# Mixture of experts in pairs: where on TensorE the result rows are spread and the next rows are turned

## The chip, the core and the metric

One core of one Trainium2 chip runs the whole program in one launch. The metric is device time in microseconds, from runs of the whole program; lower is better. One execution was recorded with the hardware profiler, and all rows below are from that execution.

## What is computed

The reference is one layer of a hybrid diffusion backbone over 384 tokens (128 prompt tokens and 256 latent tokens) of width 1024: a modulated norm, one input projection, two groups of heads scanned in both directions, an output projection, and then a mixture of 32 experts. The change touches only the mixture, which for token rows `t`, already normed, is

```
comb = gate weight of each token for each expert    (2 of 32 are not zero)
a = t @ w_gate[e];  u = t @ w_up[e]                 (1024 -> 512)
act = silu(a) * u * comb[:, e]
out += act @ w_down[e]                              (512 -> 1024)
x = x + gt2 * out                                   (gt2: one row for prompt, one for latent tokens)
y = rmsnorm(x) * final_norm_w
```

## The kernel before

The projections and the scans take the first part of the span. The experts start at 749 us of the profiled execution. They are worked off in 16 pairs (`NPAIR`), two experts side by side: expert `e` of a pair uses 64 columns of the array, so that a pair has 128 slots for tokens. A pair needs six weight matrices of 2 MB each, gate, up and down for both experts, all in float32. Each matrix has one buffer (`ring_a` gate, `ring_b` up, `mix` and `kv` down, these two in halves), and a buffer can be loaded for the next pair only when this pair's products have read it.

- **SP** (L494 to L501) issues the loads of pair `i` in a fixed order: gate when `gate_mm` says that the gate products of pair `i - 1` are done, up on `up_mm`, and the two halves of down on `down_mm`.
- **GpSimd** (L585 to L591) gathers the 128 token rows of the next pair into `xg` as soon as the rows of the current one have been turned (`xgt_mm`).
- **TensorE** (`expert_pair`, L1013): gate products (32 matmuls), up products (32), both on L1020; `turn_rows(i + 1)` on L1010, 8 transposes of the next pair's token rows into banks 0 and 1; 4 transposes of this pair's activations into bank 4 (L1027); the down products (32 matmuls, L1036) into banks 5 and 6; then `spread` (L1045): 6 matmuls with a one-hot matrix `sel_t`, which bring the pair's 128 result rows `e_y` back to their places among the 384 tokens. The six go in turn to banks 7 and 4, and each waits (`acc_added`) until VectorE has added what stood in its bank before. In the trace a float32 matmul of spread counts as two records.
- **ScalarE** (L1333): `e_silu` of the gate products, then `turned_half(i + 1)` (waits for `xgt_mm`, copies half of the turned rows out of bank 1), then the copy of the turned activations out of bank 4 (waits for `at_mm`, gives `at_ready`).
- **VectorE** (L1775): `sel_t` and half of the pair's `gt2` rows behind the gate products; then `e_act` (silu times up times gate weight, L1784, gives `hact_ready`), its half of the turned rows, the rest of the `gt2` rows, two reads of banks 5 and 6 into `e_y` (`evict`, L1791), and six additions of a spread bank to the running sum `y_acc` (L1800, printed as `x_ssd`).

Fifteen pairs run in a hardware loop on each engine; the last stands behind it. At the end ScalarE squares and sums the three blocks of 128 tokens (L1356) as soon as their additions are done, VectorE scales them (L1818), and SP stores them.

Of the kernel before, what the change touches and what calls it, by code (L numbers as in the profile page):

```python
# [5 lines left out]
P = 128  # L6
# [4 lines left out]
TT = TOK // P  # L11
# [48 lines left out]
def hybrid_step(nc, x_t, xs_t, pos_t, params, masks, w_ada, w_in, w_out, h0_ssd, s0_dn, router, final_rows, w_gate, w_up, w_down,  # L60
                h2_dram, outs):
    fp32, fp32r = mybir.dt.float32, mybir.dt.float32r
    ALU = mybir.AluOpType
    ACT = mybir.ActivationFunctionType
    ctx = ExitStack()
    with ctx:
# [9 lines left out]
        NPAIR = N_EXPERTS // 2  # L76
# [517 lines left out]
        def _(pe):  # L594
# [418 lines left out]
            def expert_pair(i, more):  # L1013
# [9 lines left out]
                if more:  # L1023
                    turn_rows(i + 1)
# [3 lines left out]
                last.then_inc(at_mm, 1)  # L1028
                pe.wait_ge(at_ready, i + 1)
                for half in range(2):  # L1030
                    for e in range(2):
                        pe.wait_ge(down_in[e][half], i * 16 + 16)
                    for n in range(2):
                        for f in (2 * half, 2 * half + 1):
                            for e in range(2):
                                last = nc.tensor.matmul(ps[64 * e:64 * e + 64, 5 + n, :], e_act_t[:, f, 64 * e:64 * e + 64],  # L1036
                                                        down[4 + e][:, f, n * 512:(n + 1) * 512], start=(f == 0), stop=(f == FK - 1),
                                                        tile_position=(0, 64 * e))
                        if half or n:
                            last.then_inc(down_mm, 1)  # L1040

                for n in range(2):
                    spread(i, n)

            def spread(i, n):  # L1045
                pe.wait_ge(y_half, i * 2 + n + 1)
                for t in range(TT):
                    m = n * TT + t
                    pe.wait_ge(acc_added, i * 6 + m + 1)
                    nc.tensor.matmul(ps[:, (7, 4)[m % 2], :], sel_t[:, t * P:(t + 1) * P], e_y[:, n * 512:(n + 1) * 512],  # L1050
                                     start=True, stop=True).then_inc(spread_mm, 1)
# [4 lines left out]
            with pe.Fori(0, NPAIR - 1) as i:  # L1056
                expert_pair(i, True)
            expert_pair(NPAIR - 1, False)

# [24 lines left out]
        def _(act):  # L1085
# [268 lines left out]
            for t in range(TT):  # L1354
                act.wait_ge(acc_added, 6 * NPAIR + t)
                link(nc.scalar.activation(x2_sq, y_acc[:, t, :], ACT.Square, accum_out=ss[:, t:t + 1]))  # L1356
                rsqrt(ss[:, 4 + t:5 + t], ss[:, t:t + 1], 1.0 / D_MODEL, ss[:, t:t + 1]).then_inc(x2_rs, 1)

        @block.vector
        def _(dve):  # L1360
# [414 lines left out]
            def expert_pair(i, more):  # L1775
                tok = slot_info[:, bass.ds(i, 1), 0] if more else slot_info[:, i, 0:1]
                gate = slot_gate[:, bass.ds(i, 1)] if more else slot_gate[:, i:i + 1]
                dve.wait_ge(gate_mm, i + 1)
# [3 lines left out]
                dve.wait_ge(up_mm, i + 1)  # L1782
                dve.wait_ge(silu_done, i + 1)
                V.scalar_tensor_tensor(e_act, e_silu, gate, ps[:, 3, :], ALU.mult, ALU.mult).then_inc(hact_ready, 1)  # L1784
                if more:
                    turned_half(i + 1)
# [8 lines left out]
                evict(1)  # L1795
                for m in range(2 * TT):
                    n, t = m // TT, m % TT
                    dve.wait_ge(spread_mm, i * 6 + m + 1)
                    a = y_acc[:, t, n * 512:(n + 1) * 512]
                    V.tensor_tensor(a, a, ps[:, (7, 4)[m % 2], :], ALU.add).then_inc(acc_added, 1)  # L1800
# [4 lines left out]
            for t in range(TT):  # L1805
                last = V.tensor_scalar(iota_w[:, t * P:(t + 1) * P], mask("iota"), float(t * P), None, ALU.add)
                if t:
                    last.then_inc(acc_added, 1)
            dve.wait_ge(acc_added, 2)
            dve.wait_ge(x1t_ready, TT)  # L1810
            dve.wait_ge(rows_ready, 1)
            with dve.Fori(0, NPAIR - 1) as i:
                expert_pair(i, True)
            expert_pair(NPAIR - 1, False)

# [113 lines left out]
```

## Time and profile before

| | |
|---|---|
| Runs of the program | 1246.27, 1246.49, 1247.17 us; median 1246.49 |
| The profiled execution's own time | 1243.97 us |
| Its span, first to last instruction | 1242.1 us |
| TensorE busy | 1123.3 us, 90% of the span |
| VectorE / ScalarE / GpSimd busy | 44% / 24% / 19% |
| Granted TensorE clock, mean over the span | 0.953 |
| Bytes moved by DMA | 284.44 MB, mean 229 GB/s over the span; 424 to 428 GB/s in most of the experts' part |
| The chain that ended last | PE 66%, DMA 21%, VectorE 7%, ScalarE 3% |

How to read it: PE's 90% says that it has work nearly all the time, not that it sets the end. The chain says where PE was what others waited for and where a transfer was. All times in us below count from the span's start. In the rows a pair's gate and up products are L1020 (`ring_a` and `ring_b`), turning of rows L1010, turning of activations L1027, down products L1036, spreading L1050.

### The profile page before, as it was taken

The numbers are of one execution on the slowest core, as the hardware profiler recorded it, in microseconds if no ns is written. First come the engines' busy times: TensorE is split into PE (matmuls) and PEld (weight loads), VectorE is DVE, ScalarE is ACT, GpSimd is POOL, SyncE is SP. The second block draws the span as 40 slices with busy tenths as digits, with TensorE's granted clock in tenths as the row PEclk, the third lists the DMA queues.
The fourth block names the chain that finished last, engine by engine and source line by source line (L and its number), as shares of the span: only waits on it lengthen the run. The fifth ranks groups of instructions, "written<-read, shape, count | busy, mean of one in ns | idle before, by whom it ended". The sixth has DMA issues, their size and how long they took to land.

```text
span 1242.1 us, 21447 instructions
## 1 busy us (share of the span) xinstructions
PE 1123.3 (90%) x8981; PEld 735.9 (59%) x8981; DVE 550.4 (44%) x1061; ACT 300.6 (24%) x640; POOL 232.7 (19%) x179
## 2 busy tenths in 40 slices
PE   3599999997798899999899788999999999999996
PEld 1499999996554689999655583333333333333332
DVE  1676775334985366666500342333222222222223
ACT  2333334346221324455200212000000000000002
POOL 0354555341131222222000101000000000000000
PEclk9799999898896999999999759999999999999999
DMA  9632333225033420000400638999999999999994
GB/s 360 216 136 69 136 136 134 69 75 215 17 128 149 171 71 3 4 37 4 153 0 1 274 123 354 428 425 426 424 426 426 425 427 424 427 425 425 425 425 166
DMA packets 52459, 284.44 MB, mean 229 GB/s; under 512 B 5248, under 2 KB 12672, under 8 KB 32928
## 3 DMA queue, kind: packets, MB, share of 16 engines
q1 hardware_dynamic: 49136, 271.66, 54.1%
q0 software_dynamic: 3248, 11.68, 2.5%
q8 instruction: 59, 0.97, 0.3%
q14 instruction: 16, 0.13, 0.0%
HBM read 278.61 MB, written 4.72 MB: 228 GB/s over the span
## 4 chain that ended last, share of the span: by engine, by line
PE 66%; DMA 21%; DVE 7%; ACT 3%; issue 1%; SPq 1%; POOL 0%; DVEq 0%; POOLq 0%; ACTq 0%
DMA ring_b<-in_w_up 19%; PE ps L647 18%; PE ps L1020 12%; PE ps L888 7%; PE ps L1036 3%; PE ps L814 3%; PE ps L1050 3%; PE ps L823 2%; PE ps L826 2%; DMA ring_b<-in_w_ada 2%; PE ps L604 2%; PE ps L717 1%; PE ps L737 1%; PE ps L746 1%; PE ps L873 1%
## 5 line engine op out<-in xcount | busy, mean ns | idle before, releaser
L647 PE MATMUL ps<-h_hi,w_split 128*128 128x392 f32 x800 | 215.4, 351 | 12.4 <-DVE h_lo L1398 12.4
L647 PEld LDWEIGHTS ps<-h_hi,w_split 128*128 128x128 f32 x800 | 149.3, 191 | 16.7 <-issue 13.2
L647 PE MATMUL ps<-h_lo,w_split 128*128 128x392 f32 x400 | 137.8, 344 | 0.0
L520 POOL TENSOR_TENSOR w_split<-ring_a,w_split 128x1024 fp32r<-128x1024 f32 x46 | 110.8, 2409 | 107.3 <-ACT w_split L1118 107.3
L1036 PE MATMUL ps<-mix,temp 128*64 128x512 f32 x256 | 112.9, 594 | 13.6 <-ACT temp L1339 13.6
L1020 PE MATMUL ps<-ring_b,temp 128*64 128x512 f32 x512 | 113.2, 594 | 12.3 <-DMA ring_b<-in_w_up 12.3
L1020 PE MATMUL ps<-ring_a,temp 128*64 128x512 f32 x512 | 113.4, 595 | 1.0 <-DVE temp L1773 1.0
L1036 PE MATMUL ps<-kv,temp 128*64 128x512 f32 x256 | 113.3, 595 | 0.0
L1050 PE MATMUL ps<-temp 128*128 128x512 f32 x192 | 92.8, 619 | 0.0
L1020 PEld LDWEIGHTS ps<-ring_b,temp 128*64 128x64 f32 x512 | 41.2, 137 | 83.3 <-issue 83.3
L1408 DVE SCALAR_TENSOR_TENSOR temp<-ps,pc,temp 128x388 f32<-128x388 f32 x136 | 84.6, 622 | 4.8
L1020 PEld LDWEIGHTS ps<-ring_a,temp 128*64 128x64 f32 x512 | 35.8, 137 | 76.1 <-issue 76.1
L1118 ACT CAST w_split<-ring_a 128x1024 fp32r<-128x1024 f32 x46 | 48.3, 1049 | 132.4 <-PE ps L647 132.4
L1335 ACT ACTIVATE temp<-ps 128x512 f32<-128x512 f32 x16 | 9.6, 597 | 289.8 <-PE ps L1020 289.8
L1036 PEld LDWEIGHTS ps<-mix,temp 128*64 128x64 f32 x256 | 33.7, 137 | 74.1 <-issue 73.2
L1800 DVE TENSOR_TENSOR x_ssd<-x_ssd,ps 128x512 f32<-128x512 f32 x96 | 66.0, 688 | 25.6 <-PE ps L1050 25.6
L647 PEld LDWEIGHTS ps<-h_lo,w_split 128*128 128x128 f32 x400 | 76.3, 191 | 0.0
L577 POOL DMA_INDIRECT temp<-h_rows,cur_tok x16 | 29.8, 1860 | 244.1 <-PE ps L1010 243.8
L554 POOL TENSOR_TENSOR temp<-bc,masks_sb 128x256 f32<-128x256 f32 x60 | 45.5, 776 | 117.6 <-DVE bc L1559 71.6
L1050 PEld LDWEIGHTS ps<-temp 128*128 128x128 f32 x192 | 29.9, 188 | 62.6 <-DVE x_ssd L1800 41.4
L1791 DVE TENSOR_TENSOR temp<-ps,temp 128x512 f32<-128x512 f32 x32 | 22.1, 692 | 98.3 <-PE ps L1036 98.3
L1574 DVE TENSOR_TENSOR temp<-temp,ps 128x512 f32<-128x512 f32 (+1 forms) x60 | 38.1, 635 | 53.2 <-PE ps L826 52.9
(279 smaller groups left out, 1590.7 us busy)
## 6 DMA issues: line engine op xcount, KB each, us to landing
ring_a<-in_w_gate SPq DMA_DIRECT2D x32, 2048.0 KB, 15.9
ring_b<-in_w_up SPq DMA_DIRECT2D x32, 2048.0 KB, 18.7
kv<-in_w_down SPq DMA_DIRECT2D x32, 1024.0 KB, 21.7
mix<-in_w_down SPq DMA_DIRECT2D x32, 1024.0 KB, 19.7
ring_a<-in_w_in SPq DMA_DIRECT2D x11, 2048.0 KB, 7.7
ring_a<-in_w_ada SPq DMA_DIRECT2D x6, 2048.0 KB, 10.0
ring_b<-in_w_ada SPq DMA_DIRECT2D x6, 2048.0 KB, 18.3
ring_a<-in_w_out SPq DMA_DIRECT2D x2, 2048.0 KB, 14.0
```

Source lines behind the costliest of these rows:

```text
L520: nc.gpsimd.tensor_tensor(w_split[:, n % 4, 1, :, :], slots[slot_of[load]][:, :, c:c + P], w_split[:, n % 4, 0, :, :].bitcast(fp32), ALU.s ...
L554: nc.gpsimd.tensor_tensor(dn_off[a][lev % 2], dn_m[a], mask(f"lev{par}_{LEVELS[lev]}").unsqueeze(1).to_broadcast([P, 4, DN_CHUNK]), ALU.mu ...
L647: last = nc.tensor.matmul(ps[:, 2 + n % 3, 0:ROW], w[:, k, :], h[:, k, :], start=(k == 0 and x == 0), stop=(k == KD - 1 and x == 2))
L814: last = nc.tensor.matmul(A[rows, h, :], off[rows, h, :], mask("eye")[rows, :] if lev == 0 else d[rows, h, :], start=True, stop=True, tile ...
L888: last = nc.tensor.matmul(ps[:, 4 + b % 4, 0:TOK], slots[slot_of[load]][:, k % KD, (b % 4) * P:(b % 4 + 1) * P], mix[:, k, :], start=(k == ...
L1020: last = nc.tensor.matmul(ps[64 * e:64 * e + 64, 2 + n, :], xg_t[:, k, 64 * e:64 * e + 64], slots[2 * n + e][:, k, :], start=(k == 0), sto ...
L1036: last = nc.tensor.matmul(ps[64 * e:64 * e + 64, 5 + n, :], e_act_t[:, f, 64 * e:64 * e + 64], down[4 + e][:, f, n * 512:(n + 1) * 512], s ...
L1050: nc.tensor.matmul(ps[:, (7, 4)[m % 2], :], sel_t[:, t * P:(t + 1) * P], e_y[:, n * 512:(n + 1) * 512], start=True, stop=True).then_inc(sp ...
L1118: nc.scalar.copy(w_split[:, n % 4, 0, :, :], slots[slot_of[load]][:, :, c:c + P]).then_inc(hi_ready, 1)
L1408: ins = V.scalar_tensor_tensor(c_acc, row[:, j:j + W5], col("conv_w", CONV_W * i + j), c_acc, ALU.mult, ALU.add)
L1574: V.tensor_tensor(dn_dd[a][g][:, at:512], dn_dd[a][g][:, at:512], ps[:, a, at:512], ALU.subtract).then_inc(d_ready[a], 1)
L1800: V.tensor_tensor(a, a, ps[:, (7, 4)[m % 2], :], ALU.add).then_inc(acc_added, 1)
```

## The change

The parts of the change:

1. On TensorE, pair `i`'s spreading no longer follows its own down products. It stands in pair `i + 1`, behind the up products. The last pair's spreading stands behind the loop.
2. On TensorE, `turn_rows(i + 1)` moves from ahead of the activation transposes to behind them, ahead of the wait for `at_ready`.
3. Spreading uses three banks (7, 5, 6) in place of two (7, 4). Banks 5 and 6 are those of the down products, so that these now wait until all six additions of the pair before are done (`acc_added`).
4. VectorE follows: `e_act` comes first, then the additions of the pair before, then its half of the turned rows, then `sel_t` and all of `gt2`. Pair 0 is taken out of the loop. ScalarE's order in `expert_pair` stays.

The diff (line numbers of the version before):

```diff
--- before.py
+++ after.py
@@ -1010,7 +1010,7 @@
                     last = nc.tensor.transpose(ps[:, b // 4, (b % 4) * P:(b % 4 + 1) * P], xg_by[:, b, :], mask("ident"))
                 last.then_inc(xgt_mm, 1)
 
-            def expert_pair(i, more):
+            def expert_pair(i, more, first=False):
                 pe.wait_ge(xgt_ready, i * 2 + 2)
                 for n, done_sem in ((0, gate_mm), (1, up_mm)):
                     for e in range(2):
@@ -1020,13 +1020,18 @@
                             last = nc.tensor.matmul(ps[64 * e:64 * e + 64, 2 + n, :], xg_t[:, k, 64 * e:64 * e + 64], slots[2 * n + e][:, k, :],
                                                     start=(k == 0), stop=(k == KD - 1), tile_position=(0, 64 * e))
                     last.then_inc(done_sem, 1)
-                if more:
-                    turn_rows(i + 1)
+                if not first:
+                    for n in range(2):
+                        spread(i - 1, n)
                 pe.wait_ge(hact_ready, i + 1)
                 for f in range(FK):
                     last = nc.tensor.transpose(ps[:, 4, f * P:(f + 1) * P], e_act_by[:, f, :], mask("ident"))
                 last.then_inc(at_mm, 1)
+                if more:
+                    turn_rows(i + 1)
                 pe.wait_ge(at_ready, i + 1)
+                if not first:
+                    pe.wait_ge(acc_added, i * 6 + TT)
                 for half in range(2):
                     for e in range(2):
                         pe.wait_ge(down_in[e][half], i * 16 + 16)
@@ -1039,23 +1044,24 @@
                         if half or n:
                             last.then_inc(down_mm, 1)
 
-                for n in range(2):
-                    spread(i, n)
-
             def spread(i, n):
-                pe.wait_ge(y_half, i * 2 + n + 1)
                 for t in range(TT):
                     m = n * TT + t
+                    if m in (0, 2):
+                        pe.wait_ge(y_half, i * 2 + 1 + m // 2)
                     pe.wait_ge(acc_added, i * 6 + m + 1)
-                    nc.tensor.matmul(ps[:, (7, 4)[m % 2], :], sel_t[:, t * P:(t + 1) * P], e_y[:, n * 512:(n + 1) * 512],
+                    nc.tensor.matmul(ps[:, (7, 5, 6)[m % 3], :], sel_t[:, t * P:(t + 1) * P], e_y[:, n * 512:(n + 1) * 512],
                                      start=True, stop=True).then_inc(spread_mm, 1)
 
             pe.wait_ge(slots_ready, 1)
             turn_rows(0)
             pe.wait_ge(rows_ready, 1)
-            with pe.Fori(0, NPAIR - 1) as i:
+            expert_pair(0, True, True)
+            with pe.Fori(1, NPAIR - 1) as i:
                 expert_pair(i, True)
             expert_pair(NPAIR - 1, False)
+            for n in range(2):
+                spread(NPAIR - 1, n)
 
 
             with pe.If(more_than_cap(pe)):
@@ -1352,7 +1358,7 @@
                 act.wait_ge(rest_dve, 3 * TT * N_EXPERTS + 1)
             nc.scalar.preload_act_table_set("natural_log_exp_and_others")
             for t in range(TT):
-                act.wait_ge(acc_added, 6 * NPAIR + t)
+                act.wait_ge(acc_added, 6 * NPAIR + t + 1)
                 link(nc.scalar.activation(x2_sq, y_acc[:, t, :], ACT.Square, accum_out=ss[:, t:t + 1]))
                 rsqrt(ss[:, 4 + t:5 + t], ss[:, t:t + 1], 1.0 / D_MODEL, ss[:, t:t + 1]).then_inc(x2_rs, 1)
 
@@ -1772,18 +1778,19 @@
                 dve.wait_ge(xgt_mm, i + 1)
                 V.tensor_copy(xg_t[:, 0:4, :], ps[:, 0, :].rearrange("p (k i) -> p k i", k=4)).then_inc(xgt_ready, 1)
 
-            def expert_pair(i, more):
+            def expert_pair(i, more, first=False):
                 tok = slot_info[:, bass.ds(i, 1), 0] if more else slot_info[:, i, 0:1]
                 gate = slot_gate[:, bass.ds(i, 1)] if more else slot_gate[:, i:i + 1]
-                dve.wait_ge(gate_mm, i + 1)
+                dve.wait_ge(up_mm, i + 1)
+                dve.wait_ge(silu_done, i + 1)
+                V.scalar_tensor_tensor(e_act, e_silu, gate, ps[:, 3, :], ALU.mult, ALU.mult).then_inc(hact_ready, 1)
+                if not first:
+                    add_spread(i - 1)
+                if more:
+                    turned_half(i + 1)
                 V.tensor_scalar(sel_t, iota_w, tok, None, ALU.is_equal)
                 of_prompt, of_sample = [slot_class[:, c, bass.ds(i, 1)] if more else slot_class[:, c, i:i + 1] for c in range(2)]
                 V.tensor_scalar(gt2_slot, gt2_row[:, 0, :], of_prompt, None, ALU.mult).then_inc(gt2_ready, 1)
-                dve.wait_ge(up_mm, i + 1)
-                dve.wait_ge(silu_done, i + 1)
-                V.scalar_tensor_tensor(e_act, e_silu, gate, ps[:, 3, :], ALU.mult, ALU.mult).then_inc(hact_ready, 1)
-                if more:
-                    turned_half(i + 1)
                 dve.wait_ge(gt2_ready, 2 * i + 1)
                 V.scalar_tensor_tensor(gt2_slot, gt2_row[:, 1, :], of_sample, gt2_slot, ALU.mult, ALU.add).then_inc(gt2_ready, 1)
                 def evict(n):
@@ -1793,25 +1800,28 @@
                 dve.wait_ge(gt2_ready, 2 * i + 2)
                 evict(0)
                 evict(1)
+
+            def add_spread(i):
                 for m in range(2 * TT):
                     n, t = m // TT, m % TT
                     dve.wait_ge(spread_mm, i * 6 + m + 1)
                     a = y_acc[:, t, n * 512:(n + 1) * 512]
-                    V.tensor_tensor(a, a, ps[:, (7, 4)[m % 2], :], ALU.add).then_inc(acc_added, 1)
+                    V.tensor_tensor(a, a, ps[:, (7, 5, 6)[m % 3], :], ALU.add).then_inc(acc_added, 1)
 
             turned_half(0)
 
             dve.wait_ge(h2_stored, 16 * TT)
             for t in range(TT):
                 last = V.tensor_scalar(iota_w[:, t * P:(t + 1) * P], mask("iota"), float(t * P), None, ALU.add)
-                if t:
-                    last.then_inc(acc_added, 1)
-            dve.wait_ge(acc_added, 2)
+                last.then_inc(acc_added, 1)
+            dve.wait_ge(acc_added, TT)
             dve.wait_ge(x1t_ready, TT)
             dve.wait_ge(rows_ready, 1)
-            with dve.Fori(0, NPAIR - 1) as i:
+            expert_pair(0, True, True)
+            with dve.Fori(1, NPAIR - 1) as i:
                 expert_pair(i, True)
             expert_pair(NPAIR - 1, False)
+            add_spread(NPAIR - 1)
 
             def finish(t):
                 dve.wait_ge(x2_rs, t + 1)
```

**TensorE, one pass of the loop before**, from the up products to the first down product (`ring_b` the up weights, `mix` and `kv` the down weights, `temp` the small buffers):

```order
L1020 MATMUL ps<-ring_b,temp 64x512 [waits w_ready3,w_ready2]
L1020 MATMUL ps<-ring_b,temp 64x512 x15
L1008 ISA
L1010 MATMUL ps<-masks_sb,temp 128x128 [waits xg_in]
L1010 MATMUL ps<-masks_sb,temp 128x128 x7
L1027 MATMUL ps<-masks_sb,temp 128x128 [waits hact_ready]
L1027 MATMUL ps<-masks_sb,temp 128x128 x3
L1032 REGISTER_ALU [waits at_ready]
L1036 MATMUL ps<-mix,temp 64x512 [waits down1_lo_in,down0_lo_in]
```

**TensorE, the same place in the change**, from the last of the six spreading matmuls (L1053; L1028 are now the activation transposes, L1041 the down products):

```order
L1053 MATMUL ps<-temp 128x512 [waits acc_added]
L1026 REGISTER_ALU
L1028 MATMUL ps<-masks_sb,temp 128x128 [waits hact_ready]
L1028 MATMUL ps<-masks_sb,temp 128x128 x3
L1008 ISA
L1010 MATMUL ps<-masks_sb,temp 128x128 [waits xg_in]
L1010 MATMUL ps<-masks_sb,temp 128x128 x7
L1034 ISA [waits at_ready]
L1037 REGISTER_ALU [waits acc_added]
L1041 MATMUL ps<-mix,temp 64x512 [waits down1_lo_in,down0_lo_in]
```

What moved: six spreading matmuls of the pair before stand between the up products and the activation transposes, the eight row transposes stand behind these, and the down products wait for the additions too.

**ScalarE, one pass of the loop in the change**, the same three instructions in the same order as before (L1341 silu, L1337 half of the turned rows, L1345 the turned activations):

```order
L1341 ACTIVATE temp<-ps 128x512 [waits gate_mm]
L1336 REGISTER_ALU
L1337 COPY temp<-ps 128x512 [waits xgt_mm]
L1345 COPY temp<-ps 128x512 [waits at_mm]
L1348 REGISTER_ALU
```

What did not move: the copy that TensorE's down products wait for stands behind the copy of the next rows, which waits for the transposes that are now issued last.

## Rows read from the trace of the kernel before

**Rows 1.** DMA share and rate by stretch; the last two columns are DMA share and GB/s

```profile
756.00:760.00 4.00, 4.00 (x22) 1.62 (x20) 1.08 (x2) 0.60 (x1) 0.56 (x1) 1.00 0.70 231
761.00:792.00 31.00, 29.91 (x130) 11.11 (x128) 9.13 (x13) 3.05 (x4) 2.20 (x2) 1.00 1.01 425
911.00:942.00 31.00, 28.91 (x124) 11.01 (x122) 9.22 (x13) 3.05 (x4) 2.16 (x2) 1.00 1.01 427
1180.00:1211.00 31.00, 28.92 (x124) 10.97 (x122) 9.22 (x13) 1.77 (x3) 0.00 (x0) 1.00 1.00 424
...
1219.00:1221.00 2.00, 0.74 (x4) 0.56 (x4) 1.77 (x2) 0.58 (x1) 0.00 (x0) 1.00 0.24 98
```

**Rows 2.** Chain that ended last: start, duration, what; experts and end

```profile
779.13 13.88 PE ps L1020 x64
...
837.90 13.88 PE ps L1020 x64
...
867.28 13.92 PE ps L1020 x64
881.65 23.13 DMA ring_b<-in_w_up
904.91 7.10 PE ps L1020 x32
912.46 23.14 DMA ring_b<-in_w_up
...
1182.19 7.09 PE ps L1020 x32
```

**Rows 3.** The same chain, not merged, from pair 14's up products to the end

```profile
1189.28 1.08 PE ps L1010 x8
...
1191.94 7.09 PE ps L1036 x32
1199.03 5.73 PE ps L1050 x12
1204.76 14.05 PE ps L1020 x64
...
1219.63 0.76 PE ps L1027 x4
...
1221.05 7.09 PE ps L1036 x32
1228.14 3.90 PE ps L1050 x8
...
1232.78 1.16 ACT temp L1356 x2
```

**Rows 4.** Waits after 720 us: engine, line, whom; us in total, times, longest

```profile
PEld ps L1050 <- DVE x_ssd L1800: 41.4, 63, 0.8
...
PE ps L1036 <- ACT temp L1339: 13.6, 16, 0.9
...
PE ps L1020 <- DMA ring_b<-in_w_up: 12.3, 10, 1.3
```

**Rows 5.** Timeline: issue of pair 15's up weights, ScalarE's two copies, the last addition

```profile
1189.31 0.81 SPq L474 DMA_DIRECT2D ring_b<-in_w_up  x2
...
1190.40 0.58 ACT L1331 COPY temp<-ps 128x512 f32<-128x512 f32 x1 [8.78 <-PE ps L1010]
...
1191.12 0.58 ACT L1339 COPY temp<-ps 128x512 f32<-128x512 f32 x1
...
1204.80 0.69 DVE L1800 TENSOR_TENSOR x_ssd<-x_ssd,ps 128x512 f32<-128x512 f32 x1 [0.18 <-PE ps L1050]
```

**Rows 6.** Timeline of SP: gate weights of pair 1 and of pair 2

```profile
756.73 0.89 SPq L474 DMA_DIRECT2D ring_a<-in_w_gate  x2
...
786.35 0.87 SPq L474 DMA_DIRECT2D ring_a<-in_w_gate  x2
```

**Rows 7.** DMA issues between 1189 and 1190.5 us: pair 15's up weights, us to landing

```profile
ring_b<-in_w_up SPq DMA_DIRECT2D x2, 2048.0 KB, 19.6
```

## The prediction

> **What bounds the kernel now.** I began with the busy shares by stretch, because the experts take 190 MB of weights through one set of buffers. From 761 us to past 1211 us the DMA engines are busy the whole time, at 425 to 427 GB/s [rows 1]. That holds early (761 to 792) as well as late. Only the start, 756 to 760, has a share of 0.70, and between 1219 and 1221 us the stream runs out. So from about 758 to 1219.5 us the transfers are one unbroken stream whose length is bytes over rate. One pair is 6 matrices of 2.10 MB and 0.52 MB of gathered rows, 13.1 MB; over 425 GB/s that is 30.8 us.
>
> The chain shows which pace TensorE keeps. Up to pair 4 it works at its own: the gate products of pairs 1, 3 and 4 begin at 779.13, 837.90 and 867.28, 29.38 us a pair [rows 2]. From pair 5 to pair 14, a step of the chain is the landing of up weights (23.1 us, nearly all of it time in the queue) and then the up products, 30.81 us from one to the next (881.65 to 912.46) [rows 2]. TensorE's own work needs 29.4 us of those 30.8; ten waits on up weights of at most 1.3 us, 12.3 us in total, are what is left over [rows 4].
>
> So in 450 us of experts there is a place where work of TensorE counts: behind the last weights. Pair 15 is no longer paced by a transfer. Its up weights were issued at 1189.31 us and land 19.6 us later, at about 1209 [rows 5, 7], but the up products start at about 1211.8, since the gate products (two halves of 14.05 us) only begin at 1204.76 [rows 3]. From there on the chain is TensorE, and then the final norm and the stores to 1242.1.
>
> **The change, step by step.**
>
> *One pass of the loop.* Before, from the chain: gate and up products 13.88, up products to down products 1191.94 - 1189.28 = 2.66, down 7.09, spreading 5.73; in sum 29.36, as read above [rows 2, 3]. Now:
> - Gate, up and down products stay: 13.88 + 7.09.
> - Spreading is 12 passes of 512 columns. Gate and up are 64 matmuls, run two by two, hence 32 passes in 13.88 us, 0.434 us each; 12 are 5.2 us, the floor. The ceiling is the 5.73 of before, in which the weight loads of L1050 waited for VectorE's additions in 63 places (41.4 us over 16 pairs, partly under running matmuls) [rows 4]. With three banks a matmul waits for an addition two matmuls back; an addition takes 0.69 [rows 5] and a matmul 0.87. I take the floor, 5.2.
> - The wait for `hact_ready` goes under the spreading (`e_act` is done before the first spread matmul is). The 12 transposes stay: 8 take 1.08 [rows 3], so 12 take 1.6.
> - The hand-over to the down products gets longer, and this speaks against the change. ScalarE still copies the turned rows first (1190.40, 0.04 after the last transpose) and the turned activations second (0.58 each), and the down products start 0.24 behind the second copy [rows 3, 5]. Before, the activation transposes lay under the first copy, and TensorE waited 0.86 a pair for the second (13.6 us in 16) [rows 4]. Now the row transposes are issued last and nothing of TensorE is left behind them: 0.04 + 0.58 + 0.02 + 0.58 + 0.24 = 1.5 us of waiting. Up end to down start, spreading left out: 1.6 + 1.5 = 3.1, where it was 2.66.
> - The down products also wait for the sixth addition. It starts 0.1 behind its matmul and takes 0.69 [rows 5], so it is done 0.8 behind the spreading, 2.3 us before it is needed. Nothing.
> - The new pass: 13.88 + 5.2 + 3.1 + 7.09 = 29.3 us, as before within 0.1. The moved stall and the third bank cancel each other.
>
> *What this is worth in the loop: nothing.* 29.3 us is still under 30.8. The first pairs get no faster stream either, for the engines are full there already [rows 1]. No spreading stands ahead of pair 1's gate products (5.7 us less, with a hand-over in pair 0 that is 1 us longer), so the gate weights of pair 2 are issued at 781.6 and not at 786.35 [rows 6]. The landings of up weights, counted back from 1182.19 in steps of 30.81, give 781.6 for pair 1 too: TensorE meets the transfers at pair 1 or 2 and not at pair 5, and then waits about 1.5 us a pair for up weights. The down weights are issued 5.6 us later in a pass (18.9 and 22.5 us behind the landing of up weights, in place of 13.3 and 16.8). SP's queue is in order, so I asked whether it can run dry: at 19 us the stream is inside the up weights of the next pair, with some 11 us of issued work left. The gather starts 6 us later and has 30 us. Where those covers hold, the stream starts (756.73, unmoved) and ends (1219.5) as before.
>
> *The last pair: +4 us.* Up products of pair 14 start with the landing, at 1182.19 [rows 2], then 7.09 + 5.2 + 3.1 + 7.09 put the gate products of pair 15 at 1204.7, where they were (1204.76 [rows 3]). Their up products end at 1218.7 or 1218.8. Before, the transposes came at 1219.63, 0.8 behind, and the down products 1.42 later, at 1221.05 [rows 3]. Now the 5.2 us of spreading pair 14, which used to be done before 1204.76, stand between. In other words the change defers 5.2 us of work by one stage for each pair, and at the end one spreading more is left behind the last up products. Down products: 1218.75 + 5.2 + 1.42 = 1225.3, which is 4.3 us later. Of that the third bank gives back 0.3 in the last spreading: the first block's last matmul is at 4 x 0.87 = 3.5 and a bit, where the chain has 3.90 [rows 3]; behind it ScalarE (1232.78) sets the end. Sum: +4.0 us. Bounds from the same rows: spreading 5.2 to 5.73 counts once at the end and once in the pass (up to +1.0), the hand-over if it were the old 0.86 instead of 1.5 would give -0.6. So +3.4 to +5.0.
>
> The sum is against the profiled execution: its 1243.97 would be 1248.0. That execution is 2.5 us under the median of the runs; I carry the difference over to the median: 1246.5 + 4.0 = **1250.5 us**.
>
> **The rivals.**
> 1. *The deeper queue makes the stream faster (the other side).* Place: the DMA queue from pair 1 on, whose gate weights are now issued earlier than they are needed by more. The stream is 461 us long, so that each per cent of rate is 4.6 us; from 0.9% (429 GB/s for 425) it outweighs the +4.0, and at 2% the time is 1250.5 - 9.2 = 1241.3. Against it: the share is 1.00 to 1.01 with the short queue of 761 to 792 and with the longer one later, and the rate is the same [rows 1]. I give it 0.06. By the Trainium skill ("DMA: Bandwidth & Descriptors", section "Where 436 GB/s comes from") the ceiling of the ports is 435 GB/s, with 425 measured for a large transfer; by the ceiling an estimate of the stream would be some 10 us shorter. The trace has 425 to 427 wherever the engines are full, the page's measured value and not its ceiling.
> 2. *TensorE becomes the bound.* It has 30.8 - 29.3 = 1.5 us a pair. If the register waits that now stand ahead of the down products, or additions that come late, cost more than that, each us beyond is paid 14 times: at 2.0 us it is 14 x 0.5 = 7 on top, 1257.5 us. The margin of the additions (2.3 us) speaks against it. 0.07.
> 3. *Part of the last pair's delay was there already.* The second half of the down products of pair 15 starts at 1221.05 + 3.5 = 1224.6, the last weights land by 1221 [rows 1, 3]: 3.5 us apart. The timed runs are 2.5 us longer than the profiled execution. If that lies in the last transfers, or if the hand-overs shrink the last pass, up to 2.5 us of the 4.0 are swallowed: 1248.0 us, within the measurement. 0.13.
>
> That the order is not as described is no rival: the rows of the program's order show it.
>
> **How the numbers follow.** The forecast has 0.74, the rivals 0.06, 0.07 and 0.13. What a measurement can tell from no change is about 0.2%, 2.5 us. The forecast and rival 2 are beyond it, rival 3 mostly within: faster 0.06, same 0.14, slower 0.80. The forecast's own range is 1249.9 to 1251.5. For 8 in 10 it goes down to 1247.5, which takes in most of rival 3 and a part of what runs differ by, and up to 1253.0, for longer hand-overs; the rest of rival 2 and rival 1 stay out.
>
> **What would show each step.** DMA share 1.0 from 761 to about 1219 us, at 425 GB/s: the loop is worth nothing. TensorE's wait for ScalarE's copy at 1.5 us a pair, not 0.86. Spreading 5.2 us in place of 5.7, hardly a wait for additions. Waits for up weights in 13 or 14 pairs, near 1.5 us each. Gate products of pair 15 at 1204.7; its down products at 1225.3. From the end of the stream to the end of the span 26.7 us, where it was 22.7. I would be wrong if the stream ends elsewhere than 1219 to 1220, if a pass of up products to up products is not 30.8, or if the down products of pair 15 start before 1223.

## The result, and the profile after

| | Before | After |
|---|---|---|
| Median of 20 runs each, same chip | 1246.47 us | 1249.85 us |
| Ratio, 95% interval | | 1.0032 (1.0022 to 1.0041) |
| Profiled execution: own time, span | 1243.97, 1242.1 us | 1249.79, 1248.0 us |
| First gate product of pair 0 | 749.44 us | 751.46 us |
| From there to the end of the span | 492.7 us | 496.5 us |
| From there to the landing of the last weights | 472.0 us | 472.0 us |

The change makes the kernel slower by 0.32%, 4.0 us (2.7 to 5.1) by the ratio and 3.4 us between the medians. The two profiled executions are 5.9 us apart. Of that 2.0 us lie ahead of the experts, in code that the change doesn't touch; over all ten further kernels profiled below, pair 0 begins anywhere from 751.05 to 755.53 us, in both orders. So below, times are compared from pair 0's first gate product. There the change costs 3.9 us, and the last weights land at the same time in both (the landing is the issue of the last down weights plus their time to landing: 1199.84 + 21.6 before, 1207.32 + 16.1 after). In E1, E3 and E4 below, one run of the twelve was 7 to 40% longer at a granted clock of 0.60 to 0.82; the ratios leave these three out.

Here is the chain of the kernel after, merged (start, duration, what). It answers to [rows 2]: the landing of up weights is on it from pair 1 on, where it was from pair 5 on, and at the same pace: from 814.53 to 1184.15 are 12 pairs, 30.80 us each.

```profile
751.46 13.97 PE ps L1020 x64
765.87 17.64 DMA ring_b<-in_w_up
783.65 7.10 PE ps L1020 x32
791.20 23.19 DMA ring_b<-in_w_up
814.53 7.10 PE ps L1020 x32
...
1184.15 7.10 PE ps L1020 x32
```

The same chain, not merged, over the last pair; it answers to [rows 3]:

```profile
1191.70 21.84 DMA ring_b<-in_w_up
...
1213.67 7.09 PE ps L1020 x32
1220.76 5.35 PE ps L1053 x12
1226.10 0.48 PE ps L1028 x4
...
1226.61 0.60 ACT temp L1345
...
1227.25 7.09 PE ps L1041 x32
1234.33 3.65 PE ps L1053 x8
```

From the end of the up products to the start of the down products it is 1227.25 - 1220.76 = 6.49 us, where it was 1221.05 - 1218.81 = 2.24. That is 4.25 us, and it is the 5.35 of spreading, less the 0.8 of waiting for the activations that it now covers, less 0.3 that the row of the transposes is shorter (0.48 for 0.76). The last spreading's first two thirds take 3.65 for 3.90.

Stretches of the kernel after (length, busy us of PE, PEld, DVE, ACT, POOL, granted clock, DMA share, GB/s), to be read beside [rows 1]: the DMA engines are full at 426 GB/s in pairs 14 and 15, and the stream runs out between 1221 and 1223, which counted from pair 0 is where it was.

```profile
1180.00:1211.00 31.00, 27.95 (x122) 11.79 (x120) 9.22 (x13) 1.67 (x3) 0.00 (x0) 1.00 1.01 426
...
1221.00:1223.00 2.00, 2.00 (x6) 0.82 (x5) 1.52 (x3) 0.00 (x0) 0.00 (x0) 1.00 0.35 143
```

Waits after 720 us (engine, line, whom; us in total, times, longest), beside [rows 4]:

```profile
PE ps L1041 <- ACT temp L1345: 22.5, 16, 1.5
PE ps L1020 <- DMA ring_b<-in_w_up: 21.3, 15, 1.7
```

TensorE waits more for both, 8.9 us more for ScalarE's copy and 9.0 more for up weights. Hardly any of the 41.4 us remain in which the weight loads of spreading waited for VectorE's additions: no row has such a wait of L1053. None of the three shows in the time of the loop.

### The profile page after: what moved, and what is told of

It is laid out like the page before. It is cut to its first block, busy times and chain, and to the rows that moved or that the text cites. A ratio compares the mean times of both kernels' runs of the same rounds, so it can differ in the third digit from the quotient of the medians.

```text
span 1248.0 us, 21462 instructions
## 1 busy us (share of the span) xinstructions
PE 1109.5 (89%) x8981; PEld 751.8 (60%) x8981; DVE 550.7 (44%) x1061; ACT 299.4 (24%) x640; POOL 220.1 (18%) x179
## 4 chain that ended last, share of the span: by engine, by line
PE 58%; DMA 29%; DVE 8%; ACT 2%; issue 1%; SPq 1%; DVEq 0%; ACTq 0%
DMA ring_b<-in_w_up 27%; PE ps L647 17%; PE ps L1020 10%; PE ps L888 7%; PE ps L814 3%; PE ps L826 2%; PE ps L823 2%; DMA ring_b<-in_w_ada 2%; DVE temp L1515 1%; DVE temp L1496 1%; PE ps L604 1%; PE ps L717 1%; PE ps L873 1%; PE ps L737 1%; PE ps L746 1%
## 5 line engine op out<-in xcount | busy, mean ns | idle before, releaser
L1041 PE MATMUL ps<-mix,temp 128*64 128x512 f32 x256 | 112.9, 594 | 22.5 <-ACT temp L1345 22.5
L1786 DVE SCALAR_TENSOR_TENSOR temp<-temp,silu_c,ps 128x512 f32<-128x512 f32 x16 | 12.0, 747 | 235.8 <-PE ps L1020 235.8
L1041 PE MATMUL ps<-kv,temp 128*64 128x512 f32 x256 | 113.3, 595 | 0.0
L1053 PE MATMUL ps<-temp 128*128 128x512 f32 x192 | 86.7, 601 | 0.0
L1041 PEld LDWEIGHTS ps<-mix,temp 128*64 128x64 f32 x256 | 33.7, 137 | 83.3 <-issue 81.1
L1020 PEld LDWEIGHTS ps<-ring_a,temp 128*64 128x64 f32 x512 | 43.7, 137 | 66.7 <-issue 65.6
L1053 PEld LDWEIGHTS ps<-temp 128*128 128x128 f32 x192 | 35.2, 190 | 51.2 <-issue 50.4
L577 POOL DMA_INDIRECT temp<-h_rows,cur_tok x16 | 17.6, 1099 | 260.6 <-PE ps L1010 260.3
L1337 ACT COPY temp<-ps 128x512 f32<-128x512 f32 x16 | 9.4, 589 | 214.8 <-PE ps L1010 214.8
## 6 DMA issues: line engine op xcount, KB each, us to landing
ring_a<-in_w_gate SPq DMA_DIRECT2D x32, 2048.0 KB, 16.1
```

What stands on the lines that cost most here:

```text
L1020: last = nc.tensor.matmul(ps[64 * e:64 * e + 64, 2 + n, :], xg_t[:, k, 64 * e:64 * e + 64], slots[2 * n + e][:, k, :], start=(k == 0), sto ...
L1053: nc.tensor.matmul(ps[:, (7, 5, 6)[m % 3], :], sel_t[:, t * P:(t + 1) * P], e_y[:, n * 512:(n + 1) * 512], start=True, stop=True).then_inc ...
```

## The experiments

The theory: the transfers pace the loop whatever TensorE's order is, and the change costs what it leaves behind the last up weights. The rivals: the longer hand-over to the down products costs (E2, E3, E5), the shared banks and the wait for the additions cost (E1), the new order costs something in each pair (E4, E6 and E7). E9, E11 and E12 ask whether the end really hangs on the last landings, and whether something better can be had of that.

The table has two times of each profiled execution, both from pair 0's first gate product, and the ratio to runs of before on the same chip. The first is one execution each, so a few tenths mean nothing.

| Kernel | First gate product to end of span, us | To landing of the last weights, us | Ratio, 95% interval |
|---|---|---|---|
| before | 492.7 | 472.0 | |
| the change | 496.5 | 472.0 | 1.0032 (1.0022 to 1.0041) |
| E1, three banks alone | 1245.2 - 752.83 = 492.4 | 472.0 | 0.9994 (0.9980 to 1.0008) |
| E2, turning alone | 1254.5 - 755.53 = 499.0 | 473.5 | 1.0047 (1.0033 to 1.0062) |
| E3, spreading alone (three banks) | 1249.3 - 752.90 = 496.4 | 471.8 | 1.0030 (1.0013 to 1.0048) |
| E4, spreading moved up to pair 8 | 1248.4 - 755.29 = 493.1 | 472.5 | 0.9994 (0.9980 to 1.0009) |
| E5, the change, activations copied first | 1249.7 - 751.99 = 497.7 | 472.1 | 1.0028 (1.0016 to 1.0040) |
| E6, before, cut loads | 1231.1 - 752.96 = 478.1 | 443.9 | 0.9894 (0.9874 to 0.9913) |
| E7, the change, cut loads | 1223.5 - 751.43 = 472.1 | 434.7 | 0.9845 (0.9829 to 0.9861) |
| E9, before, three banks, up weights in halves | 1245.2 - 753.49 = 491.7 | 474.3 | 0.9988 (0.9978 to 0.9999) |
| E11, halves from pair 11 on | 1244.6 - 752.96 = 491.6 | 472.6 | 0.9994 (0.9982 to 1.0006) |
| E12, gate and up in halves from pair 11 on | 1241.9 - 751.05 = 490.9 | 473.4 | 0.9990 (0.9980 to 1.0000) |

**E1. Three banks alone.** On TensorE (shortened; VectorE's additions read the same three banks, and ScalarE's wait at the end counts one addition more):

```diff
                 pe.wait_ge(at_ready, i + 1)
+                pe.wait_ge(acc_added, i * 6 + TT)
...
-                    nc.tensor.matmul(ps[:, (7, 4)[m % 2], :], sel_t[...], e_y[...], ...)
+                    nc.tensor.matmul(ps[:, (7, 4, 5)[m % 3], :], sel_t[...], e_y[...], ...)
```

> The kernel before with one part of the change alone: spreading goes to three banks (7, 4, 5), and the down products wait for all six additions of the pair before. My theory (the loop is paced by the transfers, and the change costs what it puts behind the last up weights) expects only the shorter last spreading: 0.3 us less than before, up to 0.8, so 1245.7 to 1246.2 us, spreading at 5.2 to 5.35 us a pair, and the DMA share at 1.0 as before. A rival, that the cost of the change lies in the shared banks and the wait for the additions, expects 2 us more or beyond.

Measured: 1246.98 us against 1246.76, no difference that the runs can tell, and 0.3 less from pair 0 on. Its chain (first pairs and last):

```profile
782.24 13.88 PE ps L1020 x64
...
811.35 13.88 PE ps L1020 x64
...
1224.48 7.09 PE ps L1037 x32
1231.57 3.65 PE ps L1051 x8
```

A pass is 811.35 - 782.24 = 29.11 us for 29.38, and it buys nothing until the last spreading. The third bank and the wait for additions cost nothing here, with banks 7, 4 and 5; the change's own banks 7, 5 and 6 run in E4, which is as fast. That rival falls.

**E2. Turning alone.** (TensorE, shortened.) The two lines of `turn_rows(i + 1)` go behind the activation transposes, the rest is before.

```diff
-                if more:
-                    turn_rows(i + 1)
                 pe.wait_ge(hact_ready, i + 1)
                 for f in range(FK):
                     last = nc.tensor.transpose(ps[:, 4, ...], e_act_by[:, f, :], mask("ident"))
                 last.then_inc(at_mm, 1)
+                if more:
+                    turn_rows(i + 1)
```

> The kernel before with another part alone: the next rows are turned behind the activation transposes, spreading where it was, two banks. My theory expects a pass of TensorE that is 1.2 us longer (0.8 wait for the activations now uncovered, and the wait for ScalarE's second copy at 1.5 in place of 0.9), 30.6 us, still under the 30.8 of a pair's transfers. Pair 15's up products then start 1.2 us later: 1247.7 us, 1.0 to 1.5 above before. The rival, that the lengthened hand-over is what makes the change slower, expects the whole of it here, 3.4 to 4 us above before.

Measured: 1253.44 us against 1246.76, 5.9 us by the ratio: worse than the whole change, and neither expectation. The chain shows why:

```profile
755.53 13.97 PE ps L1020 x64
...
786.61 13.91 PE ps L1020 x64
...
817.38 13.91 PE ps L1020 x64
...
1217.29 13.91 PE ps L1020 x64
```

The pass is 817.38 - 786.61 = 30.77 us, 1.4 more than before and close to the 1.2 expected. That is just under a pair's transfers, and no landing of weights stands on the chain in any pair. I had counted from pair 14, where before is in step with the transfers. But TensorE starts the loop behind them: before, pair 1's up products start at about 786.0, while the landings counted back give 781.6. Before wins those 4.4 us back at 1.4 us a pair; E2, at 0.04 a pair, never does. Measured from pair 0's gate products to pair 15's, E2 has 1217.29 - 755.53 = 461.76 us and before 1204.76 - 749.44 = 455.32, which is 6.4 more: 1.4 in pair 0's pass, the lag of 4.4 that is kept, and 1.3 because before also gains from a last landing of up weights that comes sooner (the section on the prediction has the estimate), less the 0.6 that E2 does win back; the terms are rounded. The last weights land 1.5 us later than before, and TensorE still reads them 4.4 us after they have landed, so they don't set this end.

In the change the longer hand-over does no such harm: pair 1's up products start 783.65 - 751.46 = 32.2 us behind pair 0's gate products, where it was 36.5, and its pass is 29.0 (E7).

**E3. Spreading alone.** The change with turning ahead of the activation transposes again.

```diff
                 if not first:
                     for n in range(2):
                         spread(i - 1, n)
+                if more:
+                    turn_rows(i + 1)
                 pe.wait_ge(hact_ready, i + 1)
...
                 last.then_inc(at_mm, 1)
-                if more:
-                    turn_rows(i + 1)
                 pe.wait_ge(at_ready, i + 1)
```

> The change with its turning undone: spreading stands behind the next pair's up products with three banks, the next rows are turned ahead of the activation transposes as before. My theory expects the time of the change, 3.7 to 4.2 us above before (1250.2 to 1250.6), although the wait for ScalarE's copy falls from 22.5 us in 16 pairs to about 14: the 5.2 us of spreading behind the last up weights are still there, and the loop is paced by the transfers. The rival of the hand-over expects most of the loss to be gone, within 1 us of before.

Measured: ratio 1.0030, and 496.4 us from pair 0 against 496.5. The wait for ScalarE's copy fell as expected and nothing came back:

```profile
PE ps L1020 <- DMA ring_b<-in_w_up: 19.3, 15, 2.3
...
PE ps L1041 <- ACT temp L1345: 14.9, 16, 1.0
```

So within the change the moved turning costs nothing that the runs can tell, and the spreading behind the up products all of it.

**E4. Back to the old place from pair 8 on**, on the base of E3:

```diff
+            expert_pair(0, True, True)
+            with pe.Fori(1, 8) as i:
+                expert_pair(i, True)
+            expert_pair(8, True, False, True)
+            with pe.Fori(9, NPAIR - 1) as i:
+                expert_pair(i, True, True, True)
+            expert_pair(NPAIR - 1, False, True, True)
```

(the last argument puts `spread(i)` behind the pair's own down products; VectorE's additions follow).

> As the kernel with the spreading alone moved, but from pair 8 on each pair's spreading stands behind its own down products again (pair 8 carries two spreadings). TensorE falls 5.2 us behind in pair 8 and can win back 30.8 - 28.9 = 1.9 us a pair, so it is back in step by pair 11. My theory expects that seven pairs in the new order cost nothing and the last pair sets the time: before less 0.3 us for the third bank, 1245.7 to 1246.5. If the new order costs something in each pair, half of the loss stays: 1.5 to 2 us above before. If falling behind makes the queue run dry, pair 8's 5.2 us show as time of their own.

Measured: 1246.67 against 1246.76 us. Its chain around the switch:

```profile
1003.75 7.09 PE ps L1020 x32
1010.84 5.35 PE ps L1055 x12
...
1025.32 5.35 PE ps L1055 x12
...
1059.67 13.91 PE ps L1020 x64
1074.02 21.99 DMA ring_b<-in_w_up
1096.15 7.10 PE ps L1020 x32
```

Pair 8 carries two spreadings, TensorE falls behind, and from 1074 us on landings pace the chain again. 1096.15 to 1003.75 is 92.4 us for three pairs, 30.8 each: falling behind cost nothing. Seven pairs in the new order and two spreadings in one pair are free; only the order in the last pairs is paid for. The ratio allows 1.1 us above before at most, and the rival of a cost in each pair asked for 1.5 to 2. The 0.3 us for the third bank don't show in this execution, which has 0.4 us more than before from pair 0 on; its last weights land 0.5 us later (472.5 for 472.0).

**E5. The copy that is waited for goes first** (the change, ScalarE):

```diff
                 nc.scalar.activation(e_silu, ps[:, 2, :], ACT.Silu).then_inc(silu_done, 1)
-                if more:
-                    turned_half(i + 1)
                 act.wait_ge(at_mm, i + 1)
                 nc.scalar.copy(e_act_t, ...).then_inc(at_ready, 1)
+                if more:
+                    turned_half(i + 1)
```

> The change, with ScalarE copying the turned activations ahead of the turned rows of the next pair, so that the down products no longer wait for both copies. My theory (paced by the transfers, 5.2 us of spreading behind the last up weights) expects the wait for that copy to fall from 22.5 us in 16 pairs to under 14, the wait for up weights to grow by about as much, and the time to stay that of the change: 3.6 to 4.2 us above before. The rival of the hand-over expects 1 us or more to come back.

Measured: 1250.73 us against 1247.69, ratio 1.0028 (the change 1.0032), nothing to tell. TensorE's wait for the copy is gone from the list but for 0.7 us in one pair, the wait for up weights is 31.5 us in 14 waits, up to 3.1. From pair 0 on this one execution is even 1.2 us longer than the change, and its trace shows a reason that no other has in its last pairs. Its chain at the end, and the granted clock (the number behind the last busy count) in pair 14's up products:

```profile
1184.77 10.05 PE ps L1020 x32
1194.82 5.35 PE ps L1053 x12
1201.59 7.09 PE ps L1041 x32
1208.67 13.73 PE ps L1020 x64
```

```profile
1184.00:1186.00 2.00, 1.23 (x4) 0.58 (x6) 0.00 (x0) 0.00 (x0) 0.00 (x0) 0.50 1.02 426
1186.00:1188.00 2.00, 2.00 (x6) 0.53 (x4) 0.00 (x0) 0.00 (x0) 0.00 (x0) 0.50 1.00 414
```

**E6 and E7. Cut loads, in both orders.** The kernels leave out loads: from pair 1 on, only 256 of the 1024 columns of the down weights are loaded; all products are made, partly on pair 0's weights.

```diff
-                        sp.dma_start(down[s][:, 2 * n:2 * n + 2, :], src[:, 2 * n:2 * n + 2, :])...
+                        sp.dma_start(down[s][:, 2 * n:2 * n + 2, 0:wide], src[:, 2 * n:2 * n + 2, 0:wide])...
```

> The kernel before, from pair 1 on with only 256 of the 1024 columns of the down weights loaded (the output is not the reference's; all products are made). A pair moves 9.96 MB, 23.4 us at 425 GB/s, so TensorE paces the loop at 29.38 us a pair: 14.3 us less than before, about 1232.3 us. Only with its sibling, the same cut of the change, does it decide something.

> The change with the same cut loads (the output is not the reference's). With TensorE pacing the loop there is no wait for up weights in which the spreading of before was hidden, so my theory expects the sign to turn: a pass of 29.16 us for 29.38 (14 passes, 3.1 us), 0.3 from the third bank at the end, pair 0 about 0.5: 3 to 4 us less than the cut kernel before, about 1228.6 us. A rival, that the new order itself costs about 0.25 us a pair, expects it 3 to 4 us above the cut kernel before.

Measured: 1232.97 and 1227.89 us. The sign turns: with TensorE as the bound the new order is 5.1 us faster, 6.0 from pair 0 on. E6, then E7:

```profile
1164.50 13.88 PE ps L1021 x64
...
1193.87 13.91 PE ps L1021 x64
```

```profile
1153.53 13.73 PE ps L1021 x64
...
1182.50 13.73 PE ps L1021 x64
```

A pass is 29.37 us in the old order and 28.97 in the new one, 0.4 less. I had 29.16 for the new one, 0.2 too much; over 14 passes that is 2.7 us, more than the 1 to 2 us by which the 3 to 4 us expected were short. Most of the 0.4 is not the order: the third bank alone made a pass 0.27 shorter (E1, 29.11 for 29.38). So with the order moved, a pass is about 0.1 us shorter than with the third bank alone. The whole change pays where TensorE paces the loop and loses here, because this loop has no use for a shorter pass. The rival of a cost in each pair falls.

**E9. Up weights in two halves**, on the base of E1 (SP, shortened; TensorE waits for the second half ahead of its fifth of eight steps):

```diff
+                elif s < 4 and half in (None, 0):
+                    sp.dma_start(slots[s][:, 0:4, :], src[:, 0:4, :]).then_inc(slot_in[s], 16)
+                if s in (2, 3) and half in (None, 1):
+                    sp.dma_start(slots[s][:, 4:8, :], src[:, 4:8, :]).then_inc(up_hi_in[s - 2], 16)
```

> The kernel before with three banks, and the up weights loaded in two halves of the contracted dimension, each with a semaphore of its own, so that the up products begin when the first half has landed. My theory says that what is left after the last transfers sets the time: up products then end 3.5 us behind the landing of the second half instead of 7.1. The last down weights land 9.7 us behind it and are then waited for about 0.5 us. So 3.1 to 3.5 us less than before with the third bank counted, 1243.2 us. If the end were not tied to the landing of the last up weights, it would be 0.3 us less than before, like the kernel with three banks alone.

Measured: 1246.34 against 1247.69 us, 0.9988 (0.9978 to 0.9999), less than half of what was expected. The wait moved to the gate weights:

```profile
1147.44 7.10 PE ps L1032 x32
...
1178.38 7.10 PE ps L1032 x32
1186.19 21.71 DMA ring_a<-in_w_gate
1208.04 13.97 PE ps L1032 x64
```

and a pair takes 1178.38 - 1147.44 = 30.94 us in place of 30.81. The landings fall behind by that much in each paced pair, and the last weights land at 474.3 us in place of 472.0, 2.3 us later. That takes back most of what the halves were to gain.

**E11 and E12. Halves only from pair 11 on**, of the up weights (E11), and of gate and up weights (E12, `g >= 0`):

```diff
+                    for part in ((0, 1) if late and g >= 1 else (None,)):
+                        for s in (2 * g, 2 * g + 1):
+                            expert_load(2 * i, s, None, part)
...
+            with sp.Fori(1, 11) as i:
+                later_loads(i, False)
+            with sp.Fori(11, NPAIR) as i:
+                later_loads(i, True)
```

> The kernel before with three banks, and the up weights in two halves only from pair 11 on, so that the loop before it keeps its 30.81 us a pair (with halves in all pairs a pair took 30.93 and the gate weights were late instead). If what follows the landing of the last weights sets the time, the up products of pair 15 end about 4.3 us behind the landing of the second halves in place of 7.1, the second half of the down products begins with the last landing, and with 0.3 us for the third bank the kernel is 2.6 to 3.3 us under before: a ratio of 0.9974 to 0.9979. If it is 1 us or less, the end hangs on something else than these landings.

> As the one with late halves of the up weights, with the gate weights in halves too from pair 11 on. The gate products need no longer wait for whole matrices, so that the up products end 3.5 us behind the landing of the second halves. The last down weights then bind: 3.0 to 3.5 us under before, within 0.7 us of its sibling. If the wait only moves, from gate to down weights, the two are the same.

Measured: 1246.09 and 1245.04 us against 1247.14, ratios 0.9994 (0.9982 to 1.0006) and 0.9990 (0.9980 to 1.0000). E11 misses its 2.6 us, and at 0.7 us by the ratio it even lies where I had written that the end hangs on something else. Its trace says otherwise. The last spreading, the last scaling of VectorE and the stores, with their time to landing:

```profile
1229.34 3.65 PE ps L1063 x8
...
1238.68 1.28 DVE x_ssd L1832
...
out<-x_ssd SPq DMA_DIRECT2D x3, 512.0 KB, 4.0
```

From pair 0 on the last scaling ends at 487.0 us, where it was 489.6 before (1237.73 + 1.28): 2.6 us earlier, as expected. The stores behind it then took 4.0 us to land in the median and not the 2.7 of before, and that execution ended 1.5 us later for it. The stores are code that E11 doesn't touch, and 2.7 or 2.8 us stand there in every other kernel. So the end moved with the landings in this one trace, and the timed runs don't confirm the gain: their interval reaches to a gain of 2.2 us. Why they don't is open.

E12 gains 1.8 us from pair 0 on. Its chain shows what binds then:

```profile
1198.97 25.52 DMA kv<-in_w_down
1224.63 3.65 PE ps L1049 x16
1228.28 3.65 PE ps L1063 x8
```

The up products of pair 15 end early, and the second half of the down products begins with the landing of the last weights. That landing is at 1224.5 - 751.05 = 473.4 us after pair 0. Before had it at 472.0, and began to use it at 1221.05 + 3.5 - 749.44 = 475.1. Had the landing stayed at 472.0, the room would be 3.1 us, and with the third bank the upper end of what I expected; the halves themselves delay it by 1.4. So the end hangs on the last landings, as the theory has it. By the ratio E12 may be 0.1% faster than before; the interval touches no change, and I would not call it a gain.

## Why the prediction was right

**The loop is worth nothing: right.** The DMA share is 1.0 at 425 GB/s to the end and a pair takes 30.8 us, in the change as before, and the last weights land at 472.0 us in both. E1 and E3 change TensorE's pass by 0.3 to 1.7 us, and E4 by 5.4 in one pair, without a trace in the time of the loop.

**TensorE's pass unchanged: nearly.** Predicted 29.3; E7, where nothing else paces it, shows 28.97 with the same instructions. The spreading was 5.35 in the chain (5.2 predicted), the wait for the copy 1.4 a pair (1.5), and the rest starts closer together than I summed.

**The last pair, +4.0 us: right, and closer than its terms.** Predicted 6.6 from up to down products, measured 6.49: the spreading took 0.15 more than the floor I had taken, and the transposes behind it 0.3 less (0.48 for 0.76), two small errors that nearly cancel. Predicted 0.3 from the third bank, measured 0.25 in the first four matmuls of the last spreading. From the last landing to the end of the span it was 20.7 us and is 24.6; the step from 22.7 to 26.7 that I asked for is that one. From pair 0 on the change costs 3.9 us, by the ratio of the runs 4.0 (2.7 to 5.1). E3 shows that it is the spreading, E4 that it is the spreading in the last pairs only.

**One step was read wrong and did no harm.** I wrote that pair 15's up weights land at about 1209 us and that the pair is "no longer paced by a transfer". The 19.6 us in [rows 7] is the median over two matrices. The first alone has 17.4 in the trace of before:

```profile
ring_b<-in_w_up SPq DMA_DIRECT2D x1, 2048.0 KB, 17.4
```

So the second has 21.8, and issued 0.4 to 0.5 us behind 1189.31 it lands at about 1211.6. The up products start at 1211.71 in the timeline. In the change issue and landing of that matrix are 1191.70 and 21.84 apart on the chain, and TensorE waits 0.3 us for it. From pair 0 on the up products of pair 15 start at 462.3 us before, 462.2 in the change and 462.3 in E1. So before, too, the landing and the end of the gate products fell together, by chance, and a faster pass could never have moved the last pair. Rival 3's hand-overs that shrink the last pass had no room for that reason. (The step from pair 14's up products to pair 15's is 29.5 us in the change and not 30.8. My estimate of the reason: no rows are gathered for a pair 16, and 0.52 MB at 425 GB/s is 1.2 us.)

**The bound for the hand-over was too kind, in a place that the change doesn't reach.** I had a pass of up to 30.8 us as free. E2 shows that it is not: a pass must be shorter than the transfers by enough to win back the lag with which the loop starts. In the change that lag is gone at pair 1, since nothing is spread ahead of it: TensorE waits 0.4 us for pair 1's up weights.

**The profiled execution.** I gave 1248.0 us for it and it had 1249.79. The 2.0 us ahead of the experts, in the unchanged part, account for it. The same holds for the 2.5 us by which I moved the forecast to 1250.5 us, where the median is 1249.85: such a difference can lie ahead of the experts. E4's execution, for one, is 6.3 us longer than that of before and starts pair 0 5.9 us later. So the other condition of rival 3, that the 2.5 us lie in the last transfers, finds no support; the longer executions of before itself were not profiled.

**The other rivals.** The deeper queue (0.06) is excluded by the rate, and TensorE as the bound (0.07) by its waits for up weights in 15 pairs.

## What to carry to other kernels

Where a stream of transfers paces a loop, ask of each moved piece of work whether it ends up behind the last landing. There it costs its length, less the waits that it covers (here 5.35 less 0.8). Elsewhere it cost nothing here as long as TensorE could catch up again. Moving a stage into the next pass leaves it over at the end, so keep the old order in the last passes, or keep the new one for loops that the engine itself paces (there the whole change gained 0.4 us a pair, 0.27 of it from the third bank). And slack of an engine against the stream is not free to spend down to zero: it is what wins back the lag at the start.

## What the runs showed of the hardware

**The granted clock can fall in waits that look harmless, and the length of the wait doesn't decide alone.** In the change, waits for up weights of 1.6 us left it at 1.00. In E3 every second pair waited 2.0 to 2.3 us, and the up products behind it took 8.8 us and not 7.1. In E5 every second pair waited 3.0 to 3.1 us, and its up products took 8.4 to 8.8, once 10.05 us. But E4 waited 2.05 to 2.45 us in each of the pairs 1 to 8 and lost nothing, and neither did E3 in pair 14 behind 2.08 us. E3 in pair 12, then E4 in pair 8 (start, duration, in brackets the wait):

```profile
1123.85 8.78 PE L1020 MATMUL ps<-ring_b,temp 128*64 128x512 f32 x32 [2.08 <-DMA ring_b<-in_w_up]
```

```profile
1003.75 7.09 PE L1020 MATMUL ps<-ring_b,temp 128*64 128x512 f32 x32 [2.05 <-DMA ring_b<-in_w_up]
```

E3, two stretches across that wait (granted clock before the DMA share):

```profile
1122.00:1124.00 2.00, 0.15 (x2) 0.19 (x4) 0.00 (x0) 0.40 (x1) 0.00 (x0) 0.97 0.97 406
1124.00:1126.00 2.00, 2.00 (x6) 0.72 (x7) 0.00 (x0) 0.00 (x0) 0.00 (x0) 0.50 1.01 422
```

In E3 the loss feeds back: a pair with slow up products waits only 0.4 us for the next weights, and the clock holds there. What separates E4's waits from E3's no run here shows. In a loop that the transfers pace the loss is hidden, except in the last pairs, where E5's profiled execution paid 1.2 us for it.

**Smaller transfers in a full queue cost a little.** With the up weights in four transfers of 1 MB a pair and not two of 2 MB, a pair took 30.94 us for 30.81, at the same 13.1 MB. In E12, with the gate weights in 1 MB transfers too, it took 1184.82 - 1153.73 = 31.09 us.
